# Expert loop: the place of piece 4's cast and of the next expert's first cast in ScalarE's queue

### What does this kernel compute?

```python
def expert_block(args):
    xc, e = args
    return (jax.nn.silu(xc @ w_gate[e]) * (xc @ w_up[e])) @ w_down[e]
ys = lax.map(expert_block, (xs, chunk_e))
```

### What does the change do?

In ScalarE's queue, the cast of piece 4 leaves the end of the preceding expert's last chunk (and, for expert 0, the stretch before the loop) and goes into the expert's own first chunk, behind the first SiLU. In each chunk, the cast of the first half of the transposed hidden values (`a_hi(j, 0)`) now stands ahead of the cast of the next expert's piece 0. No other engine's program changes.

```diff
                     x_hi(0)
-                    split_hi(0, 4, None)
 
                     def body(e, j, first, ahead):
                         silu(j, 0)
+                        first(lambda: split_hi(e, 4, None))
                         silu(j, 1)
+                        a_hi(j, 0)
                         ahead(lambda: split_hi(e + 1, 0, j + 1))
-                        a_hi(j, 0)
                         first(lambda: split_hi(e, 5, None))
                         a_hi(j, 1)
...
-                        ahead(lambda: [split_hi(e + 1, q, j + 1) for q in (2, 3, 4)])
+                        ahead(lambda: [split_hi(e + 1, q, j + 1) for q in (2, 3)])
```

### What does the profiler show before the change?

How to read it: one execution, slowest core, us unless ns; L and a number is a source line. 1 busy time by engine, 2 the same in 40 slices (tenths; PEclk the granted TensorE clock), 3 DMA queues, 4 the chain that set the end, 5 groups by cost and what they waited for, 6 DMA issues and landing times. The chain is left out here.

```text
span 3120.3 us, 39719 instructions
## 1 busy us (share of the span) xinstructions
PE 2535.2 (81%) x13702; PEld 2037.7 (65%) x13703; DVE 1786.3 (57%) x1935; ACT 1148.3 (37%) x1532; POOL 940.0 (30%) x736
## 2 busy tenths in 40 slices
PE   2599838889489889946899999998998959988872
PEld 1479725658378788835776676685685549887762
DVE  6488765536575666563337437437436553557676
ACT  0421133341354555543223223224123433555663
POOL 0132049964032222230025107107105101232333
PEclk8799969999699999975898998999998879999996
DMA  9411003351475676551222222313203143558776
GB/s 396 154 41 42 13 31 105 122 182 34 165 274 207 245 266 249 208 216 56 70 85 78 88 85 84 81 51 120 86 28 121 48 170 134 212 192 308 268 288 224
DMA packets 121385, 454.46 MB, mean 146 GB/s; under 512 B 11824, under 2 KB 45104, under 8 KB 93648
## 3 DMA queue, kind: packets, MB, share of 16 engines
q1 hardware_dynamic: 102416, 376.73, 33.8%
q0 software_dynamic: 18880, 76.55, 6.8%
HBM read 395.96 MB, written 65.67 MB: 148 GB/s over the span
## 5 line engine op out<-in xcount | busy, mean ns | idle before, releaser
L195 PE MATMUL ps<-w_low,x_high 128*128 128x256 f32 x1504 | 436.5, 290 | 19.4 <-DVE x_low L836 18.7
L196 PE MATMUL ps<-w_high,x_low 128*128 128x256 f32 x1504 | 426.4, 283 | 0.0
L197 PE MATMUL ps<-w_high,x_high 128*128 128x256 f32 x1504 | 426.2, 283 | 0.0
L826 DVE TENSOR_TENSOR w_low<-w_raw,w_high 128x2048 fp32r<-128x2048 f32 x160 | 408.3, 2578 | 26.5 <-ACT w_high L772 25.1
L772 ACT CAST w_high<-w_raw 128x2048 fp32r<-128x2048 f32 x184 | 347.9, 1907 | 126.3 <-DMA w_raw<-in_experts 125.3
L2088 POOL TENSOR_SCALAR work<-work,small 128x256 f32<-128x256 f32 x128 | 162.9, 1273 | 578.4 <-DMA work<-acs_rows 332.4
L195 PEld LDWEIGHTS ps<-w_low,x_high 128*128 128x128 f32 x1504 | 289.2, 192 | 37.6 <-issue 33.0
L196 PEld LDWEIGHTS ps<-w_high,x_low 128*128 128x128 f32 x1504 | 289.4, 192 | 0.3
L197 PEld LDWEIGHTS ps<-w_high,x_high 128*128 128x128 f32 x1504 | 289.0, 192 | 0.0
L195 PE MATMUL ps<-ssm_h_low,piece_high 128*128 128x512 f32 x640 | 255.4, 399 | 20.0 <-DVE piece_low L2195 20.0
L196 PE MATMUL ps<-ssm_h_high,piece_low 128*128 128x512 f32 x640 | 252.0, 394 | 0.0
(11 more groups left out here) (408 smaller groups left out, 5593.7 us busy)
## 6 DMA issues: line engine op xcount, KB each, us to landing
w_raw<-in_experts SPq DMA_DIRECT2D x192, 1024.0 KB, 6.3
work<-in_ada_w SPq DMA_DIRECT2D x6, 4096.0 KB, 18.7
work<-in_ada_w SPq DMA_DIRECT2D x96, 256.0 KB, 2.8
yrows<-work POOLq DMA_DIRECT2D x47, 512.0 KB, 3.0
work<-acs_rows SPq DMA_DIRECT2D x32, 512.0 KB, 7.8
work<-in_ssm_xbc SPq DMA_DIRECT2D x24, 512.0 KB, 3.4
work<-x_parked SPq DMA_DIRECT2D x24, 512.0 KB, 3.3
x_parked<-work SPq DMA_DIRECT2D x24, 512.0 KB, 2.6
```

The costliest lines, as they stand in the source:

```text
L195: nc.tensor.matmul(out_, lh, rl, start=start, stop=False)
L196: nc.tensor.matmul(out_, ll, rh, start=False, stop=False)
L197: return nc.tensor.matmul(out_, lh, rh, start=False, stop=stop)
L826: nc.vector.tensor_tensor(wlo[:, q], raw[:, slot[q]], whi[:, q].bitcast(f32), ALU.subtract).then_inc(lo_done, 1)
```

### What were the times without the change?

| | before |
|---|---|
| time, median of 3 | 3119.3 us (3117.07 to 3121.64) |
| the profiled execution | 3121.95 us, its span 3120.3 us |
| mean granted TensorE clock | 0.905 |
| TensorE matmul (PE) busy | 2535.2 us, 81% |
| VectorE (DVE) busy | 1786.3 us, 57% |
| ScalarE (ACT) busy | 1148.3 us, 37% |
| GpSimd (POOL) busy | 940.0 us, 30% |
| casts of pieces (L772) | 184 of 1907 ns |
| low parts on VectorE (L826) | 160 of 2578 ns, 408.3 us |
| low parts on GpSimd (L690) | 30 of 4798 ns |

### What was predicted before the run?

The prediction counted time only where TensorE has no longer wait later in the chunk. About 9 us off in two-chunk experts and 5 us on in one-chunk experts gave about 4 us off: 3115 us, range 3107 to 3123.

### Did it help?

Slower: a run takes 0.71% more time than it did.

The kernel became slower: 3143.49 us as the median of five runs (3133.5 to 3145.05), against 3118.58 us for the kernel before in as many. The ratio is 1.0071, with a 95% interval of 1.0052 to 1.0091, that is about 22 us more (the medians lie 25 us apart; the text goes by the ratio).

What follows compares the result with a forecast made beforehand.

Steps and rivals of the forecast that it cites:

- The gain in experts of several chunks: First chunk of two-chunk experts: first hidden_low about 0.65 us earlier, all of it counting; about 14 times 0.62, 9 us off.
- That one-chunk experts gain nothing from the first half: One-chunk experts (about 16 with a successor): earlier first hidden_low gains nothing, as TensorE waits 2.40 us later for the last.
- 0.4 us given back: One-chunk experts: GpSimd's subtraction no longer collides with piece 4's, 4.97 us becoming 4.6, which returns 0.4.
- the price of the new order in one-chunk experts: Next first piece's cast at 913.6 instead of 912.94; VectorE's subtraction ends 0.2 to 0.5 us later; sixteen times 0.3, 5 us on.
- The strongest way to the other side: VectorE delayed 0.66 us in all sixteen, spreading into next loads; two-chunk experts gain half: 3126 us; over 0.2% slower given 0.11.

### Why was the prediction wrong?

The prediction was 3115 us (3107 to 3123), a gain of 4; the kernel took 3143.49 us.

1. **What made the loss.** The main cause is the second half of the change, the first hidden cast ahead of the cast of the next expert's piece 0. With it alone the kernel took 3155.27 us, a ratio of 1.0108 to the kernel before; with piece 4's cast behind the first SiLU alone it took 3107.15 us, 0.9962. The two ratios multiply to 1.0070, and the whole change measured 1.0071. The hidden cast waits for TensorE's transposes, and ScalarE works in order, so the wait is handed on to piece 0's cast, to GpSimd's subtraction behind it, and to all that waits for that.

2. **The gain in experts of several chunks: right as a mechanism, but the term was off.** The prediction took 0.62 us off for each of about 14 such experts, from the hidden values being ready earlier. The traces have 12. With piece 4's cast moved alone, the first chunk of such an expert fell by 1.04 us behind a one-chunk expert (20.79 to 19.75) and by 0.80 behind a long one (20.86 to 20.06). With the whole change it fell by 0.63 behind a one-chunk expert (to 20.16), which meets the forecast size by luck, and rose by 0.95 behind a long one (to 21.81).

3. **That one-chunk experts gain nothing from the first half: wrong.** With piece 4's cast moved alone they took 23.70 us behind a one-chunk expert and 23.40 behind a long one, where they had 24.23 and 24.09. Piece 4's subtraction is done earlier, so GpSimd's no longer runs into it (4.61 us in place of 4.95), and the last hidden_low comes earlier. The prediction had this effect, as 0.4 us given back, but counted it only against the loss.

4. **The step that failed: the price of the new order in one-chunk experts.** The prediction said that GpSimd's subtraction comes later, and of VectorE's behind it "its end, and all behind it, moves later by 0.2 to 0.5 us. Sixteen times 0.3 is 5 us on." With the new order of the hidden cast in one-chunk experts only, the kernel took 1.0041 times the kernel before, against 0.9962 without the new order: 0.79%, about 25 us over the 18 experts of one chunk that have a successor, where 5 were forecast. The shift itself was read well. In one such expert it was 9.56 us from the end of piece 4's cast to the end of piece 5's subtraction before (922.05 less 912.49) and 9.89 after (925.81 less 915.92), 0.33 later. But VectorE's copy of the output behind it moved from 13.48 us (925.97 less 912.49) to 14.99 us (930.91 less 915.92), by 1.51. The other 1.18 us came with the down products at half clock: most took 0.63 us where they took 0.39, at a granted clock of 0.64 over the stretch. TensorE reached the wait ahead of them earlier and left it later, and the one longer wait of 3.36 us in place of 2.40 was followed by the fall to 1.2 GHz. By the Trainium skill, "TensorE: Matmul & The Clock Gate", Part 1, "the default state is throttled, and activity releases the throttle"; this trace agrees, with stretches at half clock behind the long waits (mean 0.64 in the one just named) and 1.00 where TensorE was busy throughout (1189 to 1197 us). The prediction priced earlier arrival at TensorE as harmless where it ends in a wait, and had no term for the clock. With products that nothing reads put into that gap of one-chunk experts, the whole change took 1.0030 times the kernel before in place of 1.0071, so the clock there is a real part of its time. The kernel before fell to 0.9980 by the same filling, so about 7 of the 22 us would be what the change adds through that gap's clock, a difference that is not clear of the noise of the ratios.

5. **The step that was missing: the last chunk of long experts.** The prediction costed the later cast of piece 0 only where an expert has one chunk. In a long expert's last chunk the cast moved by 2.2 us against the output's copy, the reload of piece 0's buffer with it (3.18 us ahead of the copy before, 0.99 after), and piece 4's load stands behind that reload in SyncE's queue. Over the 12 experts that follow a long one, piece 4's cast started 9.20 us behind the copy in place of 7.85, and TensorE's wait ahead of the first down products went from 0.86 to 1.97 us. The last chunks of long experts gave a part back, as they took 18.68 us in place of 19.19. With the new order in long experts only, the kernel took 1.0017 against 0.9962 without it: 0.55%, about 17 us, where the prediction had nothing. Putting the old order back in long experts alone brought the cast to 7.81 us, the wait to 0.74 us and the ratio from 1.0071 to 1.0041. That the reload's place in the queue is what delays piece 4 is read from the traces; no run changed the order of the loads by itself.

6. **The strongest way to the other side** was named as the delay spreading into the loads of the next expert, at 3126 us. The kind was right, but it was put in the one-chunk experts and without the clock, and the range did not reach the measured time.

What stays open: how the direct delay, the late reload and the clock divide the loss. The prices in the two kinds of expert, 0.79% and 0.55%, add to 1.34%, and both together cost 1.09%; either they overlap or the branches in those two kernels cost something. It also stays open why in the kernel with the new order in one-chunk experts only the first chunks behind a one-chunk expert were slow (21.01 us, with piece 5's transfer late in the one looked at).

### What carries over to other kernels?

An engine that works in order hands every wait on to what stands behind it. So before moving a short instruction ahead of a long one, ask what it waits for, and follow the long one's whole train, buffer reloads included, in every kind of loop turn, also where the compute path has slack. Where a change makes one of TensorE's waits longer, its price need not be the wait alone: look at the granted clock of what follows. Whether an earlier arrival by itself costs anything was not measured here, as the end of the wait moved too. And test the halves of a two-part reordering apart: here one was worth 12 us and the other cost 34.

### What did the runs show of the hardware?

- Stretches of TensorE at 1.2 GHz followed its waits, more often behind longer ones, but the length of one wait does not tell it alone. With the hidden cast moved alone the waits ahead of the last down products were 3.27 us and the loops had 75 us at half clock; in the kernel before and with piece 4's cast moved alone they were 2.4 and 2.24 us, with 24 and 38 us at half clock. With the new order in long experts only they were 2.3 us or less, and 58 us were at half clock, about half of it behind the other wait, ahead of the first down products.
- Filling the gap in one-chunk experts with unread products cut 48 us at half clock from the whole change and gave back 13 us, 0.27 us for each, and some 20 us from the kernel before, for 6 us. By the Trainium skill, "TensorE: Matmul & The Clock Gate", Terms, the penalty is about the throttled time times (1 − K/N), here a half, which as an estimate would be 24 us for the former; the measured 13 us is less, and decides. It is a net figure: the branch costs in the same runs, and chunks behind long experts were longer in the filled kernel's trace (23.04 us in place of 21.81).
- GpSimd's and VectorE's subtractions of 2048 columns did not run side by side. One that met the other's end took longer by the overlap (GpSimd 4.95 us in place of 4.58), and VectorE's ended 2.15 us behind GpSimd's in all 18 cases of either trace, near its own 2.28 us. The Trainium skill, "GPSIMD Engine Reference", 1. Specifications, names the SBUF interfaces as shared with VectorE, with contention for instructions with two SBUF inputs; these rows agree. VectorE's products and subtractions with one input in PSUM kept 0.42 us beside a running GpSimd subtraction.
